# Splitting the conformer output and the normalised residual straight from PSUM, with the order of ScalarE, VectorE and GpSimd changed between the last heads and the MLP

## The diff under test

The conformer output is no longer kept in float32: ScalarE writes its high half from PSUM with the bias, and VectorE subtracts that from PSUM plus bias, in two pieces. The residual's transposed channels go to other places of PSUM (`h_channels`), and their halves are made from there in eight pieces of 128 columns, with the gain in the same instruction; the product tile `h32` is dropped. The low halves of pieces 0, 3 and 5 go from GpSimd to VectorE. ScalarE converts piece 0 later (behind `stream(17)`, one of the last conversions of the input projection), piece 2 after head 7's exponential, the weights of head 7 ahead of piece 3, and piece 7 behind the norm's root. The second short convolution's raw tile gets memory of its own and no longer shares that of the keys, so two waits go. VectorE's list is changed to match.

```diff
--- before
+++ after
 POOL_RING = (6, 9, 14, 16, 17, 18)
-POOL_LO = (0, 3, 5, 11, 17)
+POOL_LO = (11, 17)
 
...
 
-        sc_s = [sb("sc_s", [P, 3, SC_W], F32), k32[:, 0:3 * SC_W].rearrange("p (i c) -> p i c", i=3)]
+        sc_s = [sb("sc_s", [P, 3, SC_W], F32)]
         sc_cu = sb("sc_cu", [P, SC_W], F32)
...
         dw_odd = sc32
-        s_hi = sb("s_hi", [P, 2, P], F32R)
+        R_S = at[0]
+        sc_s += [sb("sc_s1", [P, 3, SC_W], F32, R_S)]
+        s_hi = sb("s_hi", [P, 2, P], F32R, R_S)
         s_lo = sb("s_lo", [P, 2, P], F32R)
+        assert 3 * SC_W * 4 <= 4 * P * 4
         conf32 = sb("conf32", [P, 2, P], F32)
...
         R_R = max(at[0], end_e)
-        h32 = sb("h32", [P, KT, P], F32, R_E)
-        hn_hi = sb("hn_hi", [P, KT, P], F32R)
+        hn_hi = sb("hn_hi", [P, KT, P], F32R, R_E)
         hn_lo = sb("hn_lo", [P, KT, P], F32R)
...
 
-        bank_read = {"ssq": (std_done, 2), "q": (q_evac, 1), "qt": (q_ready, 4), "lnt": (ln_step, 4), "lnb": (z_done, 2), "pw": (conf_bias, 2)}
+        bank_read = {"ssq": (std_done, 2), "q": (q_evac, 1), "qt": (q_ready, 4), "lnt": (ln_step, 4), "lnb": (z_done, 2), "pw": (conf_ready, 2)}
         for i in range(NC3):
...
 
-        def g_of(first, k0, n):
-            return prm[:, first + k0:first + k0 + n].unsqueeze(2).broadcast_to([P, n, P])
+        def h_channels(k):
+
+            return ps[:, (0, 1, 4, 5)[k // 2], P * (k % 2):P * (k % 2 + 1)]
 
...
                 pool.wait_ge(sc_copied, i + 1)
-            split_lo2(0)
             for i in range(3):
...
             short_conv(1)
-            for m in POOL_LO[1:]:
+            for m in POOL_LO:
                 split_lo2(m)
...
                     act.wait_ge(t_done, HEADS)
-                    act.wait_ge(sc_step, 2 * SC_STEPS)
                 elif m == 4:
...
 
-            split_hi2(0)
             key_hi(3, (0,))
...
             for o in range(2):
-                nc.scalar.activation(conf32[:, o, :], ps[:, bank("pw"), P * o:P * (o + 1)], ACT.Identity,
-                                     bias=prm[:, B_PW + o:B_PW + o + 1]).then_inc(conf_bias, 1)
-            act.wait_ge(conf_bias, 2)
-            nc.scalar.activation(mix_hi[:, 4:6, :], conf32[:, :, :], ACT.Copy).then_inc(conf_hi, 1)
+                nc.scalar.activation(mix_hi[:, 4 + o, :], ps[:, bank("pw"), P * o:P * (o + 1)], ACT.Identity,
+                                     bias=prm[:, B_PW + o:B_PW + o + 1]).then_inc(conf_hi, 1)
             weights_hi(4)
...
             stream(17)
+            split_hi2(0)
             weights_hi(5)
...
             split_hi2(1)
+            exp(7)
             split_hi2(2)
-            exp(7)
             weights_hi(6)
             nc.scalar.preload_act_table_set("sqrt_and_others")
+            weights_hi(7)
             split_hi2(3)
-            weights_hi(7)
+            mixed_hi(2)
             short_hi(1)
-            mixed_hi(2)
             split_hi2(4, slice(0, 1))
...
             for i in range(2):
-                act.wait_ge(h32_done, i + 1)
-                nc.scalar.activation(hn_hi[:, 4 * i:4 * i + 4, :], h32[:, 4 * i:4 * i + 4, :], ACT.Copy).then_inc(hhi_done, 1)
-                split_hi2(6 + i)
+                act.wait_ge(ht_done, i + 1)
+                for k in range(4 * i, 4 * i + 4):
+                    nc.scalar.activation(hn_hi[:, k, :], h_channels(k), ACT.Copy, scale=prm[:, G2 + k:G2 + k + 1]).then_inc(hhi_done, 1)
+                if i == 0:
+                    split_hi2(6)
             act.wait_ge(h_done, 2)
...
             nc.scalar.activation(h_std[:, 0:1], h_ss[:, 0:1], ACT.Sqrt, scale=1.0 / D, bias=eps[:, :]).then_inc(hstd_done, 1)
+            split_hi2(7)
 
...
                 dve.wait_ge(fill_done, FILL_NO[name] + 1)
-                if j:
-                    dve.wait_ge(kev_lo, 3 * PAIRS)
                 nc.vector.tensor_reduce(sc_s[j][:, i, :], ps[:, bank(name), 0:2 * SC_W].rearrange("p (a c) -> p c a", a=2), AX.X, ALU.add).then_inc(sc_evac, 1)
...
             key_evac(3, 1)
-            dve.wait_ge(conf_hi, 1)
-            nc.vector.tensor_tensor(mix_lo[:, 4:6, :], conf32[:, :, :], mix_hi[:, 4:6, :].bitcast(F32), ALU.subtract).then_inc(conf_ready, 1)
+            for o in range(2):
+                dve.wait_ge(conf_hi, 2)
+                nc.vector.scalar_tensor_tensor(mix_lo[:, 4 + o, :], ps[:, bank("pw"), P * o:P * (o + 1)], prm[:, B_PW + o:B_PW + o + 1],
+                                               mix_hi[:, 4 + o, :].bitcast(F32), ALU.add, ALU.subtract).then_inc(conf_ready, 1)
             row_max(5)
...
             short_evac(1, 2)
-            split_lo2(1)
+            split_lo2(0)
             normalize(7)
             weights_lo(6)
-            split_lo2(2)
+            split_lo2(1)
             out_sum(6)
             weights_lo(7)
+            mixed_lo(2)
+            split_lo2(2)
+            out_sum(7)
+            mixed_lo(3)
+            split_lo2(3)
             short_lo(1)
-            mixed_lo(2)
-            out_sum(7)
             split_lo2(4, slice(0, 1))
-            mixed_lo(3)
 
...
 
-            def gained(i):
-                dve.wait_ge(ht_done, i + 1)
-                nc.vector.tensor_tensor(h32[:, 4 * i:4 * i + 4, :], ps[:, i, :].rearrange("p (k c) -> p k c", c=P), g_of(G2, 4 * i, 4),
-                                        ALU.mult).then_inc(h32_done, 1)
-
             def gained_lo(i):
-                dve.wait_ge(hhi_done, i + 1)
-                nc.vector.tensor_tensor(hn_lo[:, 4 * i:4 * i + 4, :], h32[:, 4 * i:4 * i + 4, :], hn_hi[:, 4 * i:4 * i + 4, :].bitcast(F32),
-                                        ALU.subtract).then_inc(hlo_done, 1)
+
+                for k in range(4 * i, 4 * i + 4):
+                    dve.wait_ge(hhi_done, k - k % 2 + 2)
+                    nc.vector.scalar_tensor_tensor(hn_lo[:, k, :], h_channels(k), prm[:, G2 + k:G2 + k + 1],
+                                                   hn_hi[:, k, :].bitcast(F32), ALU.mult, ALU.subtract).then_inc(hlo_done, 1)
 
...
             split_lo2(4, slice(1, 2))
-            gained(0)
             gained_lo(0)
             residual(1)
-            gained(1)
+            split_lo2(5)
             gained_lo(1)
             split_lo2(6)
-            split_lo2(7)
             dve.wait_ge(hstd_done, 1)
             nc.vector.reciprocal(h_rstd[:, 0:1], h_std[:, 0:1]).then_inc(hrstd_done, 1)
+            split_lo2(7)
 
...
                     elif k >= 4:
-                        pe.wait_ge(conf_ready, 1)
+                        pe.wait_ge(conf_ready, k - 3)
                     else:
...
                     pe.wait_ge(ot_ready, PAIRS)
-                for k in range(4):
-                    c = HALF * i + P * k
-                    ins = nc.tensor.transpose(ps[:, i, P * k:P * (k + 1)], h[:, c:c + P], ident)
+                for k in range(4 * i, 4 * i + 4):
+                    ins = nc.tensor.transpose(h_channels(k), h[:, P * k:P * (k + 1)], ident)
                 ins.then_inc(ht_done, 1)
...
                     m = FIRST_E2["m1", q] + j
-                    if q == 0:
-                        pe.wait_ge(hlo_done, j + 1)
                     w = slot2[m % SLOT2]
...
                         k = 4 * j + i
+                        if q == 0:
+                            pe.wait_ge(hlo_done, k + 1)
                         c = slice(HALF * i, HALF * (i + 1))
...
                             pe.wait_ge(*lo2_ready(m, i // 2 if len(split_parts(m)) > 1 else 0))

```

More of the change, by code:

```diff
@@ L301, in build @@
         tap_done = sem("tap_done")
-        ln_step, ln_act, z_done, z_exp, silu_step, shi_done, s_ready, conf_bias, conf_hi, conf_ready = (sem(n) for n in (
-            "ln_step", "ln_act", "z_done", "z_exp", "silu_step", "shi_done", "s_ready", "conf_bias", "conf_hi", "conf_ready"))
+        ln_step, ln_act, z_done, z_exp, silu_step, shi_done, s_ready, conf_hi, conf_ready = (sem(n) for n in (
+            "ln_step", "ln_act", "z_done", "z_exp", "silu_step", "shi_done", "s_ready", "conf_hi", "conf_ready"))
         sc_evac, sc_step, sc_hi, sc_ready = (sem(n) for n in ("sc_evac", "sc_step", "sc_hi", "sc_ready"))
@@ L309, in build @@
         rsum_done, o_done, ot_hi, ot_ready, ot_late = (sem(n) for n in ("rsum_done", "o_done", "ot_hi", "ot_ready", "ot_late"))
-        wo_done, h_done, ht_done, h32_done, hhi_done, hlo_done = (sem(n) for n in (
-            "wo_done", "h_done", "ht_done", "h32_done", "hhi_done", "hlo_done"))
+        wo_done, h_done, ht_done, hhi_done, hlo_done = (sem(n) for n in (
+            "wo_done", "h_done", "ht_done", "hhi_done", "hlo_done"))
         hss_done, hstd_done, hrstd_done = (sem(n) for n in ("hss_done", "hstd_done", "hrstd_done"))
```

## The computation

```python
def reference(x, meta_tokens, mix_norm_g, w_in, ...):
    h = jnp.concatenate([meta, x], axis=1)             # 16 meta + 1024 tokens, 1024 channels
    hn = _rmsnorm(h, mix_norm_g[l])
    proj = hn @ w_in[l]
    q, k, v, f_logit, conf_a, conf_gate, sc_b, sc_c, sc_u = jnp.split(proj, splits, axis=-1)
    log_f = jax.nn.log_sigmoid(f_logit + b_forget[l])
    attn = _fox_attention(q, k, v, log_f)               # 8 heads x 64, causal, decay bias
    glu = conf_a * jax.nn.sigmoid(conf_gate)
    dw = _causal_dwconv(glu, w_conf_dw[l]) + b_conf_dw[l]            # 31 taps, 256 channels
    conf = jax.nn.silu(_layernorm(dw, conf_ln_g[l], conf_ln_b[l])) @ w_conf_pw[l] + b_conf_pw[l]
    sc = sc_b * _causal_dwconv(sc_c * sc_u, w_sc_conv[l])            # 3 taps, 256 channels
    h = h + jnp.concatenate([attn, conf, sc], axis=-1) @ w_out[l]    # 1024 x 1024
    hn = _rmsnorm(h, mlp_norm_g[l])
    h = h + jnp.square(jax.nn.relu(hn @ w_mlp1[l])) @ w_mlp2[l]      # 1024 -> 4096 -> 1024
    return _rmsnorm(h, final_norm_g)[:, N_META:]
```

## Where the time went without the edit

| | |
|---|---|
| time, median of 3 runs | 324.54 us (324.42 to 324.72) |
| profiled execution, span of the slowest core | 322.8 us (cores from 318.3 to 322.8) |
| PE busy | 286.3 us (89%) |
| DVE (VectorE) busy | 250.9 us (78%) |
| ACT (ScalarE) busy | 175.2 us (54%) |
| POOL (GpSimd) busy | 115.5 us (36%) |
| transfers | 56.30 MB, mean 174 GB/s |

### One profiled run, no edit

The page is one execution under the profiler, slowest core; times in us unless marked ns, Lnnn a source line. Parts: engine busy times, 40 slices in busy tenths (PEclk is TensorE's granted clock), DMA queues, the critical chain, the costliest instruction groups (busy, mean ns, idle before and its releaser), DMA issues.

```text
span 322.8 us, 4391 instructions; the slowest of 8 cores (318.3 to 322.8 us)
## 1 busy us (share of the span) xinstructions
PE 286.3 (89%) x1693; PEld 255.4 (79%) x1693; DVE 250.9 (78%) x289; ACT 175.2 (54%) x227; POOL 115.5 (36%) x114
## 2 busy tenths in 40 slices
PE   6889299999999888989993998577999999999992
PEld 5889198999999887988993996456788888888871
DVE  2999994757699999888929896656977597877874
ACT  2755647552331513606544593363977858867743
POOL 0662552002114998888017267541060410000000
PEclk9999877999999999999997799685999999999998
DMA  7947642342116201002273319944799999999921
GB/s 158 284 133 177 192 148 69 132 130 72 60 41 218 61 15 64 2 1 65 67 260 130 114 35 326 315 147 174 220 293 341 333 339 340 342 340 338 335 99 66
DMA packets 11845, 56.30 MB, mean 174 GB/s; under 512 B 1448, under 2 KB 2600, under 8 KB 7216
## 3 DMA queue, kind: packets, MB, share of 16 engines
q1 hardware_dynamic: 11824, 56.02, 54.2%
HBM read 55.49 MB, written 0.52 MB: 173 GB/s over the span
## 4 chain that ended last, share of the span: by engine, by line
DVE 23%; PE 23%; DMA 20%; POOL 15%; ACT 10%; issue 8%; SPq 0%; ACTq 0%; POOLq 0%; DVEq 0%
DMA raw_r<-in_w 10%; POOL dw L570 7%; PE ps L1336 6%; DMA raw_x<-in_w 5%; POOL conf L568 5%; ACT slot L803 5%; PE ps L1337 5%; PE ps L1338 5%; DVE slot L1176 5%; DMA x_raw<-in_xt 4%; DVE x L919 4%; PE ps L1431 2%; DVE wv_lo L905 2%; DVE hn_lo L1275 1%; DVE dw L1009 1%
## 5 line engine op out<-in xcount | busy, mean ns | idle before, releaser
L1336 PE MATMUL ps<-wv_hi,x 128*116 128x256 f32 (+1 forms) x144 | 43.0, 298 | 10.5 <-ACT v_raw L621 6.6
L1176 DVE TENSOR_TENSOR slot<-raw_r,slot 128x2048 fp32r<-128x2048 f32 (+1 forms) x21 | 44.6, 2138 | 7.8 <-ACT slot L803 7.6
L803 ACT ACTIVATE slot<-raw_r 128x2048 fp32r<-128x2048 f32 (+1 forms) x23 | 40.2, 1762 | 17.9 <-DMA raw_r<-in_w 9.1
L1337 PE MATMUL ps<-wv_lo,x 128*116 128x256 f32 (+1 forms) x144 | 41.4, 287 | 0.0
L1338 PE MATMUL ps<-wv_hi,x 128*116 128x256 f32 (+1 forms) x144 | 41.4, 287 | 0.0
L1336 PEld LDWEIGHTS ps<-wv_hi,x 128*116 128x116 f32 x144 | 26.5, 184 | 12.0 <-ACT v_raw L621 6.8
L803 ACT ACTIVATE slot<-raw_x 128x2048 fp32r<-128x2048 f32 x15 | 28.5, 1910 | 12.6 <-DMA raw_x<-in_w 12.6
L1176 DVE TENSOR_TENSOR slot<-raw_x,slot 128x2048 fp32r<-128x2048 f32 x12 | 28.8, 2404 | 6.5 <-ACT slot L803 6.5
L1336 PE MATMUL ps<-x,w_hi 128*128 128x348 f32 x96 | 31.6, 329 | 0.7 <-DVE w_lo L895 0.7
L1337 PE MATMUL ps<-x,w_hi 128*128 128x348 f32 x96 | 30.8, 321 | 0.0
L1338 PE MATMUL ps<-x,w_lo 128*128 128x348 f32 x96 | 30.8, 321 | 0.0
(11 more groups left out here) (217 smaller groups left out, 733.2 us busy)
## 6 DMA issues: line engine op xcount, KB each, us to landing
raw_r<-in_w SPq DMA_DIRECT2D x21, 1024.0 KB, 10.6
raw_x<-in_w SPq DMA_DIRECT2D x15, 1024.0 KB, 10.0
raw<-in_w SPq DMA_DIRECT2D x19, 512.0 KB, 4.1
x_raw<-in_xt SPq DMA_DIRECT2D x8, 290.0 KB, 3.6
x_raw<-in_xt SPq DMA_DIRECT2D x8, 232.0 KB, 5.3
raw<-in_w_v SPq DMA_DIRECT2D x3, 520.0 KB, 5.9
raw<-in_w_v SPq DMA_DIRECT2D x2, 260.0 KB, 4.6
h<-in_x_own SPq DMA_DIRECT2D x1, 512.0 KB, 7.5
```

The lines of the kernel that those rows point to most:

```text
L803: nc.scalar.activation(slot2[m % SLOT2][:, 0, c], raw2[raw2_slot(m)][:, c], ACT.Copy).then_inc(hi2_done, 1)
L1176: nc.vector.tensor_tensor(t[:, 1, c], raw2[raw2_slot(m)][:, c], t[:, 0, c].bitcast(F32), ALU.subtract).then_inc(lo2_done, 1)
L1336: nc.tensor.matmul(dst, stat[0], mov[0], start=first, stop=False)
L1337: nc.tensor.matmul(dst, stat[0], mov[1], start=False, stop=False)
```

## Measured

Slower: a run takes 0.84% more time than it did.

The changed kernel takes 327.70 us against 324.63 us for the kernel before: ratio 1.0084, 95% interval 1.0057 to 1.0111. It is slower by 3 us where 4 us faster was forecast. One run of 337.4 us, with a lower clock on some cores, is left out of that ratio; such runs of any kernel count in the medians given here, but in no ratio.

The account below looks back on a forecast made before the run. The heads (159 to 216 us) and the hand-over to the MLP were taken to bound the kernel, with the MLP's start setting the end. Starting the MLP 4.1 us earlier gave 324.5 - 4.1, about 320.4 us, range 317.4 to 323.4.

Parts of the forecast that it names:

- the MLP's start sets the end: From first MLP matmul, TensorE runs 95.7 us without pause; the end follows its start, if transfers start earlier too.
- Piece 11: Weight stream: issued after piece 6 is split, near 222.3 us instead of 226.53, moving the stream by about the MLP's gain.
- the conformer output would be 6 us earlier: Ahead of head 5: ScalarE's wait for piece 0 goes; row maximum starts near 167 instead of 173.04 us.
- piece 2 would be issued late and hold up head 6's weights: Heads: piece 2 issued after piece 0's split near 187.5 us; weights at 196.4 instead of 192.23, losing the 6 us won.
- the hand-over from there to the MLP would shrink from 27.5 to 19.2 us: Before the MLP: low half split from PSUM ready near 215.2 us, MLP start near 215.6, 4.1 us earlier.
- Head 7's weights no longer waited for the short convolution: Heads: no wait for GpSimd's short convolution (201.98 us before); projection's first half ends near 212.3 instead of 212.77 us.
- The strongest way to slower: Heads: piece 2 lands after 10.6 us plus 4 more of delay, TensorE idles at low clock, about 326 us; slower 0.09.

## Afterwards

### Why the prediction was wrong

The main cause of the slower kernel is that the low half of weight piece 0 is made 18.6 us later, counted from the issue of piece 0's load. The buffer it frees is piece 2's, and all later loads are queued behind piece 2. In the changed kernel piece 2 was issued at 190.6 us instead of 172.9, next to nothing was transferred for 20 us before it, and ScalarE waited 9.45 us for it ahead of head 6's weights, which start at 199.22 us instead of 192.23. With nothing but piece 0's two halves put earlier, on the same engines, the changed kernel took 318.7 us instead of 327.7; with the low half early on GpSimd, as before the change, 317.4; with piece 0 alone moved late in the kernel before (and head 7's exponential taken ahead of piece 2), 331.7 instead of 324.6.

Point by point (times are of the core profiled; the changed kernel's reached the issue of piece 0 0.8 us earlier than that of the kernel before, so counted from there the misses in start times below are 0.8 us larger):

- **That the MLP's start sets the end: right.** The first MLP matmul came 2.7 us later (222.43 against 219.69) and TensorE's last 3.0 us later; over the eight kernels timed, the time less that start (from the issue of piece 0) varied by 3.2 us while the start moved by 17. Piece 11, whose earlier load was to move the stream up too, was forecast at 222.3 us and issued at 228.78.
- **That the conformer output would be 6 us earlier: right.** Head 5's row maximum was forecast near 167 us and started at 166.13 (before: 173.04), of which 0.8 us is the difference between the cores.
- **That piece 2 would be issued late and hold up head 6's weights: right in mechanism, mis-sized.** The prediction had it issued at 187.5 us and the weights at 196.4; they were 190.6 and 199.22. VectorE reached the subtraction of piece 0 at 188.31 us, as it first waits 1.85 us for head 7's scores and then takes two sums of the short convolution that TensorE delivers until 187.9. The forecast let the step move up with VectorE's list, but it also hangs on what another engine delivers. That is 2.8 us of the 6.8 us between forecast (215.6) and measured start (222.43) of the MLP.
- **That the hand-over from there to the MLP would shrink from 27.5 to 19.2 us: this step failed by the other 4.0 us.** It took 222.43 - 199.22 = 23.2 us; 3.0 us of the miss lie before the projection's first half was done (forecast 15.9 us after head 6's weights, measured 18.9), 1.0 us behind it. Head 7's weights no longer waited for the short convolution, as forecast, but they also wait until TensorE has used head 6's weights, since both use one buffer: they came at 204.16 us, 4.9 us after head 6's. And the projection's last part waited 3.19 us on TensorE for the short convolution's low half, which stands behind piece 3's 2.28 us on VectorE. About half of the 4.0 us is the late piece's again: with piece 0 early the hand-over took 21.2 us, on GpSimd and on VectorE alike.
- **What the hand-over did win: right in sign.** It shrank by 4.3 us, and what paid was GpSimd's absence. With the low halves of pieces 3 and 5 put back on GpSimd in the changed kernel, and the residual still split from PSUM, it was 27.5 us again and the kernel took 334.0 us. There GpSimd's subtraction held up half of piece 4 on VectorE (5.53 us instead of 1.22), which stands ahead of the residual's low half. The split of the residual from PSUM has no gain of its own that this run shows; it was not run alone.
- **The strongest way to slower came in its outcome, not by its cause.** It named piece 2's wait, with a landing after 10.6 us and an end of 326 us. The landing took 6.8 us, as in the sum; the issue was late instead, so its 326 us near the measured 327.7 is in part luck. With the MLP at the end of a chain of unhidden waits, two misses of 3 to 4 us were enough to turn the sign, and the chance of 0.09 for slower took no account of it.

The clock is no cause of its own, but it adds to the loss. Its granted mean over the windows from 200 to 230 us is 0.77 in both kernels (0.74, 0.84 and 0.74 before; 0.64, 0.70 and 0.96 after), yet between head 6's weights and the first MLP matmul it is 0.68 in the changed kernel against 0.85 before, and 0.92 with piece 0 early. Behind the 7.11 us for which TensorE stood idle until head 6's weights were there, the product with them took 2.29 us instead of 1.30, and the matmuls of 512 columns started at least 0.42 us apart from 204.57 to 206.85 us, instead of 0.23, which is the lower level of the clock (1.2 GHz). By these rows the lower clock there cost about 2 us, an estimate.

Moving ScalarE's conversion of piece 2 behind the weights of heads 6 and 7 gave back 1.6 us only (326.1 us): the weights were free at 190.47 us, but piece 3 had not landed until 203.45, and held up the next output of the heads, and TensorE then waited 6.6 us for piece 2's low half.

### What to carry to other kernels

Before moving a buffer's last reader later, write down which load reuses the buffer, what is queued behind that load, and when the first of it is wanted: here a 2.3 us subtraction, made late, held back one load by 18.6 us and the next by 9.9, and cost 9 to 10 us. Which engine does the work mattered little for piece 0 (317.4 against 318.7 us), when it does it mattered most; a step that frees a buffer belongs in the first gap after its input is there. And time a moved step by what it waits for on the other engines, not by its place in its own list.

### What the runs showed of the hardware

A subtraction on VectorE with both inputs in SBUF, begun while one of GpSimd is under way, stands still until that ends, and does not merely go slower. In the kernel with pieces 3 and 5 on GpSimd, GpSimd's ended at 209.93 + 4.56 = 214.49 us and VectorE's, begun at 210.19, at 216.64, that is 2.15 us later, near its 2.28 us alone. With an input in PSUM it does not wait. Both are in the kernel before, beside one GpSimd subtraction of 4.54 us (its timeline):

```profile
202.21 4.54 POOL L526 TENSOR_TENSOR slot<-raw_r,slot 128x2048 fp32r<-128x2048 f32 x1 [2.17 <-ACT slot L803]
...
203.12 1.36 DVE L1152 TENSOR_TENSOR pt<-ps,pt 116x1152 fp32r<-116x1152 f32 x1 [4.52 <-ACT pt L737]
204.40 2.50 DVE L1170 TENSOR_TENSOR mix_lo<-sc,mix_hi 128x128 fp32r<-128x128 f32 x1
```

The first of VectorE's, from PSUM, takes its usual 1.36 us; the second, 128x128 from SBUF, takes 2.50 us where it takes 0.28 in the changed kernel, and ends 0.15 us after GpSimd's. The other way round GpSimd is the one that waits. In the kernel before, the same multiplication of GpSimd takes 0.40 us alone and 2.38 us when begun 0.16 us after a VectorE subtraction, and ends 0.26 us after it:

```profile
195.14 0.40 POOL L550 TENSOR_TENSOR sc_tap<-sc_cu,prm 128x128 f32<-128x128 f32 x1
...
195.99 2.28 DVE L1176 TENSOR_TENSOR slot<-raw_x,slot 128x2048 fp32r<-128x2048 f32 x1
...
196.15 2.38 POOL L550 TENSOR_TENSOR sc_tap<-sc_cu,prm 128x128 f32<-128x128 f32 x1
```

The Trainium skill, "SBUF — State Buffer", section "Who interferes with whom", says that a VectorE instruction with two SBUF inputs contends with a GpSimd instruction that reads SBUF. It calls the shared pair of ports an exclusive lock, with the order of issue deciding who is blocked. The traces agree with both, by the rows above.

So the 3.36 us of the conformer's low half in the earlier trace rows was some 0.4 us of work and a wait for GpSimd's subtraction of piece 0, which ended at 172.84 us, 0.27 us before it; a subtraction of the same size (128x256, at 162.45 us) took 0.41 us. Made from PSUM in two pieces it takes 0.61 us, in the changed kernel and also beside that GpSimd subtraction: with piece 0 put back it ran from 168.75 us while this was under way:

```profile
167.68 4.61 POOL L529 TENSOR_TENSOR slot<-raw_x,slot 128x2048 fp32r<-128x2048 f32 x1 [13.37 <-ACT slot L805]
```

Reading from PSUM takes such a step out of GpSimd's way.
